# First squares added up on VectorE, and the first modulation rows loaded ahead of the last column of x

**Profile.** How to read it: one execution, slowest core, us unless ns; L and a number is a source line. 1 busy time by engine, 2 the same in 40 slices (tenths; PEclk the granted TensorE clock), 3 DMA queues, 4 the chain that set the end, 5 groups by cost and what they waited for, 6 DMA issues and landing times.

```text
span 965.3 us, 10823 instructions; the slowest of 8 cores (959.4 to 965.3 us)
## 1 busy us (share of the span) xinstructions
PE 915.5 (95%) x4046; PEld 739.2 (77%) x4046; DVE 683.7 (71%) x950; ACT 372.2 (39%) x589; POOL 155.8 (16%) x112
## 2 busy tenths in 40 slices
PE   7899999999999999999999999999999967989996
PEld 6677888777878888888888888888876743668884
DVE  0499953858778687786877768777488736469975
ACT  4224121433331423324234142331455433368873
POOL 0000038121311213112131121311245000000000
PEclk9999999999999999999999999999999987989998
DMA  8397211052340513405134051240234488039992
GB/s 263 111 292 216 85 32 57 2 155 84 109 154 22 177 63 109 153 25 193 48 107 153 32 182 63 102 147 12 77 129 157 50 227 290 1 106 335 332 328 97
DMA packets 35024, 127.31 MB, mean 132 GB/s; under 512 B 4082, under 2 KB 5274, under 8 KB 34588
## 3 DMA queue, kind: packets, MB, share of 16 engines
q1 hardware_dynamic: 33524, 123.48, 38.6%
q10 hardware_dynamic: 1032, 1.57, 1.4%
q0 software_dynamic: 416, 1.57, 0.5%
HBM read 124.51 MB, written 2.10 MB: 131 GB/s over the span
## 4 chain that ended last, share of the span: by engine, by line
PE 75%; DVE 10%; DMA 9%; issue 2%; POOL 2%; ACT 2%; DVEq 0%; POOLq 0%; ACTq 0%
PE ps L745 19%; PE ps L747 19%; PE ps L746 19%; PE ps L1194 6%; DMA line_dram<-line 3%; PE ps L752 3%; PE ps L1211 3%; DMA w_raw<-wstream_in 2%; DMA bias<-line_dram 2%; POOL acc L675 2%; DVE op_lo L1805 1%; PE ps L1131 1%; DMA late_raw<-w_modT_in 1%; PE ps L1060 1%; DVE w_lo L2215 1%
## 5 line engine op out<-in xcount | busy, mean ns | idle before, releaser
L1935 DVE SCALAR_TENSOR_TENSOR x<-ps,gate_v,x 128x512 f32<-128x512 f32 x176 | 129.3, 747 | 44.0 <-PE ps L747 43.4
L1307 ACT ACTIVATE op_hi<-s_sums 128x512 fp32r<-128x512 f32 x72 | 44.5, 628 | 199.9 <-PE ps L747 102.9
L745 PE MATMUL ps<-h_lo,op_hi 128*128 128x512 f32 x288 | 112.6, 391 | 3.0 <-DVE res L1978 1.8
L745 PE MATMUL ps<-u_lo,op_hi 128*128 128x512 f32 x288 | 112.7, 391 | 0.3 <-DVE u_lo L1990 0.3
L746 PE MATMUL ps<-h_hi,op_lo 128*128 128x512 f32 x288 | 112.1, 389 | 0.0
L747 PE MATMUL ps<-u_hi,op_hi 128*128 128x512 f32 x288 | 112.1, 389 | 0.0
L747 PE MATMUL ps<-h_hi,op_hi 128*128 128x512 f32 x288 | 112.1, 389 | 0.0
L746 PE MATMUL ps<-u_hi,op_lo 128*128 128x512 f32 x288 | 112.1, 389 | 0.0
L1805 DVE TENSOR_TENSOR op_lo<-w_raw,op_hi 128x512 fp32r<-128x512 f32 x90 | 74.8, 832 | 30.9 <-ACT op_hi L1307 29.8
L745 PE MATMUL ps<-t_lo,op_hi 128*128 128x512 f32 x216 | 84.2, 390 | 1.5 <-DVE op_lo L1805 1.2
L1805 DVE TENSOR_TENSOR op_lo<-s_sums,op_hi 128x512 fp32r<-128x512 f32 x72 | 58.0, 816 | 37.9 <-ACT op_hi L1307 37.8
(11 more groups left out here) (258 smaller groups left out, 1812.4 us busy)
## 6 DMA issues: line engine op xcount, KB each, us to landing
w_raw<-wstream_in SPq DMA_DIRECT2D x91, 512.0 KB, 4.7
raw_h<-wstream_in SPq DMA_DIRECT2D x51, 512.0 KB, 12.9
late_raw<-w_modT_in SPq DMA_DIRECT2D x48, 512.0 KB, 3.5
mod_raw<-w_modT_in SPq DMA_DIRECT2D x24, 512.0 KB, 7.1
x<-xT_in SPq DMA_DIRECT2D x8, 512.0 KB, 10.5
wo_hi<-wo_in SPq DMA_DIRECT2D x1, 3072.0 KB, 14.7
line_dram<-line ACTq DMA_DIRECT2D x1, 1536.0 KB
w_uq<-uq_in SPq DMA_DIRECT2D x1, 1024.0 KB, 7.7
```

The lines of the kernel that those rows point to most:

```text
L745: pe.matmul(psum, wh, al, start=start, stop=False, **group)
L1307: act.activation(op_hi[:, m % RING, :], op_source(i, m), ACT.Copy).then_inc(hi_split, 1)
L1935: dve.scalar_tensor_tensor(out=x[:, d, half(h)], in0=ps[:, y_bank(i, n), :], scalar=gate_v[:, 0, d:d + 1], in1=x[:, d, half(h)], op0=ALU.m ...
```

**Old kernel.**

- median of 3 runs: 967.57 us (967.39 to 1050.61)
- profiled execution: 967.53 us, of it 965.3 us from the first to the last instruction on the slowest core
- spans of the 8 cores: 959.4 to 965.3 us
- PE, DVE, ACT busy: 95%, 71%, 39% of the span
- start of the matmuls of the step: 46.4 us on the slowest core

**Reference program.**

```python
c_act = jax.nn.silu(c)
mod = c_act @ w_mod[l] + b_mod[l]           # 9 x 1024 numbers
sh1, sc1, g1, sh2, sc2, g2, sh3, sc3, g3 = jnp.split(mod, N_MOD, axis=-1)
h = modulate(rms_norm(x, norm_ffn1[l]), sh1, sc1)
#   rms_norm(x, g) = x * rsqrt(mean(x*x, -1) + EPS) * g ;  modulate = h * (1 + scale) + shift
x = x + FFN_RES_WEIGHT * g1[:, None, :] * swiglu(h, ffn1_gate[l], ffn1_up[l], ffn1_down[l])
```

**Change tried.** SyncE issues the first two modulation rows ahead of the last column of x. ScalarE squares the last column in two halves. VectorE adds the squares of columns 0 to 6 into `first_acc`, six additions of 128x1024, and then sums modulation rows 0 and 1 before it waits for the deviations; `lo_part(0)` and `lo_part(1)` each move one place back. TensorE totals `first_acc` (8 matmuls) when all six additions are done, runs two `keep_warm` instead of one, totals each half of the last column's squares (4 matmuls each, each half signalled by itself), makes the two spreads and three `keep_warm` instead of two. A square from column 4 on waits for an addition instead of a total. `first_acc` lies where `first_r` is written later.

```diff
-WARM_TOTAL, WARM_SPREAD = 1, 2
+WARM_TOTAL, WARM_SPREAD = 2, 3
...
-            for c in range(KC):
+            for c in range(KC - 1):
                 load_x(c)
-            weights_behind = {1: (0, 1), 2: (2,), 3: (3,), 11: (4,), 13: (5,), 19: (6,)}
-            for m in range(len(EARLY_MODS)):
+            load_early(0)
+            load_early(1)
+            load_x(KC - 1)
+            load_weights(0)
+            load_weights(1)
+            weights_behind = {2: (2,), 3: (3,), 11: (4,), 13: (5,), 19: (6,)}
+            for m in range(2, len(EARLY_MODS)):
...
             def first_totals():
-                for c in range(KC):
-                    pe.wait_ge(first_squared, c + 1)
-                    for h in range(NH2):
-                        mm = token_sums(r_bank(h), first_squares[:, c % SQUARE_SLOTS, half(h)], c == 0, c == KC - 1)
-                    mm.then_inc(first_totaled, 1)
+                pe.wait_ge(squares_added, KC - 2)
+                for h in range(NH2):
+                    token_sums(r_bank(h), first_acc[:, half(h)], True, False)
+                keep_warm(WARM_TOTAL)
+                for h in range(NH2):
+                    pe.wait_ge(first_squared, KC + h)
+                    token_sums(r_bank(h), first_squares[:, (KC - 1) % SQUARE_SLOTS, half(h)], False, True
+                               ).then_inc(first_totaled, 1)
...
                     if c >= SQUARE_SLOTS:
-                        act.wait_ge(first_totaled, c - SQUARE_SLOTS + 1)
-                    act.activation(first_squares[:, c % SQUARE_SLOTS, :], x[:, c, :], ACT.Square
-                                   ).then_inc(first_squared, 1)
+                        act.wait_ge(squares_added, max(c - SQUARE_SLOTS, 1))
+                    for part in (slice(0, T),) if c < KC - 1 else (half(0), half(1)):
+                        act.activation(first_squares[:, c % SQUARE_SLOTS, part], x[:, c, part], ACT.Square
+                                       ).then_inc(first_squared, 1)
                 for h in range(NH2):
-                    deviation(h, D, (first_totaled, KC))
+                    deviation(h, D, (first_totaled, h + 1))
...
+            def first_squares_added():
+                for c in range(1, KC - 1):
+                    dve.wait_ge(first_squared, c + 1)
+                    if c > 1:
+                        dve.wait_ge(squares_added, c - 1)
+                    dve.tensor_tensor(first_acc[:], first_acc[:] if c > 1 else first_squares[:, 0, :],
+                                      first_squares[:, c % SQUARE_SLOTS, :], ALU.add).then_inc(squares_added, 1)
```

More of the change, by code:

```diff
@@ L210, in build @@
         first_r = sb("first_r", [P, T], F32, acc_at)
+        first_acc = sb("first_acc", [P, T], F32, acc_at)
         late_raw = sb("late_raw", [P, D], F32, acc_at)
@@ L321, in build @@
         first_squared = sem("first_squared")
+        squares_added = sem("squares_added")
         first_totaled = sem("first_totaled")
@@ L1250, in _ @@
             first_totals()
-            keep_warm(WARM_TOTAL)
             spread(0)
@@ L1882, in first_norm @@
                     first_tile(0, half(h), ps[:, r_bank(h), :])
-                lo_part(1)
+                lo_part(0)
                 for h in range(NH2):
                     first_lo(0, half(h), h + 1)
+                lo_part(1)
                 early_modulation(2)
@@ L2302, in _ @@
                                    1.0, None, ALU.add))
+            first_squares_added()
             dve.wait_ge(c_ready, 1)
+            early_modulation(0)
+            early_modulation(1)
+            column_modulation(0)
             invert(0)
```

**Predicted.** TensorE's totals of squares bound the front (to 37.13 us), then VectorE until 55.52. Column 1 starts at 35.3 + 11.8 + 1.14 = 48.2 instead of 55.5 us: 967.5 - 7.3 = 960.2 us, range 956.8 to 962.8.

**Effect.** The edit saved 0.86% of the run time.

The changed kernel took 959.78 us (median; 957.7 to 960.23), the kernel before beside it on the same chip 967.48. The ratio is 0.9914, 95% interval [0.9899, 0.9928]: 8.3 us gained, between 7.0 and 9.8, where 7.3 were forecast (the two medians alone differ by 7.7 us). The profiled execution took 960.01 us, its slowest core is core 1 with a span of 957.8 us (spans 951.1 to 957.8, before 959.4 to 965.3). Executions in which one die ran at a lower clock are left out of every ratio here, and the later parts of the profiles of four experiments (e1, e3, e7 and e8, on cores 6 and 7) fell into that state, so that only their first 90 us are read.

A forecast was written before the change was run, and what follows sets the result against it.

The forecast's parts named there:

- The squares on VectorE: Start: six additions at about 1.2 us, five hidden between landings of x; totals of `first_acc` can start at 21.2 us.
- TensorE up to the spreads: First totals 3.43 us, `keep_warm` 3.4, second totals 3.43, then spreads; both spreads written at 35.3 us, at the low clock.
- Rival 1: Clock rises under the second totals: these and the spreads run faster, 3.0 us more gain, 957.2 us; chance 0.18.
- VectorE and the loads: Modulation rows hidden, column 1 starts at 48.2 us, 7.3 us gained; chunk 3 issued at 37.1, landed at 41.7, no cost.
- 11.8 + 1.14: Second half of `first_tt` to products of column 1: 11.8 us as before, plus 1.14 us for `lo_part(0)` now inside.
- Rivals 3 and 4: Modulation rows come too late up to 90 us, 961.4 to 965 us, 0.08; chunk 3 comes late, 968.7 us, 0.02.
- The sign given for rival 4: In the profile after, ScalarE waiting for chunk 3 at 42 us would show that chunk 3 comes late.
- rival 4: Chunk 3, its issue held behind the spreads, lands late and the kernel gets slower: 968.7 us; chance 0.02.
- the distance from there to the down products unchanged: From the products of column 1, forecast at 48.2 us, to the down products the time stays as before.
- Rival 2: Clock falls in TensorE's holes of column 0 and reaches into column 1, at most 1.7 us lost: 961.9 us; chance 0.12.

The follow-up runs named there:

- e1: The changed kernel without the two `keep_warm` ahead of the last totals; ratio to the kernel before 0.9882.
- e3: The changed kernel with two more `keep_warm` in column 0, behind TensorE's wait for the low part of chunk 3; ratio to the kernel before 0.9913.
- e7: The changed kernel with high and low parts of chunks 0 and 1 moved ahead of the deviations and diagonals; ratio to the kernel before 0.9863.
- e8: The changed kernel without `keep_warm` ahead of the last totals, splits of chunks 0 and 1 interleaved with the deviations; no ratio, mean first down product 82.4 us.
- e5: The changed kernel again, unaltered, on another chip than the result; ratio to the kernel before 0.9902.
- e4: The kernel before with only the rows' part: modulation rows 0 and 1 loaded earlier and summed ahead of the first deviation; ratio to the kernel before 0.9976.
- e6: The changed kernel with two more `keep_warm` ahead of TensorE's wait for the low part of chunk 3; ratio to the kernel before 0.9878.
- e2: The changed kernel with modulation rows 0 and 1 loaded behind all columns of x, as before; ratio to the kernel before 0.9899.
- e9b: The kernel of e8 with one `keep_warm` ahead of TensorE's wait for the low part of chunk 3; ratio to the kernel before 0.9869.
- e9: The kernel of e8 run again, unaltered, for its ratio; ratio to the kernel before 0.9877.

**Why the prediction came out as it did.**

The time was 959.8 against 960.2, but one step missed, and two clock effects of opposite sign stand behind the agreement, which is in part luck.

- *The squares on VectorE.* The totals of `first_acc` were put at 21.2 us and started at 20.8 on core 1; an addition took 1.23 us (1.22 taken from a row of the same shape), and five of six were hidden between landings, as said.
- *TensorE up to the spreads.* 3.58, 3.62, 3.21 and 3.64 us for first totals, `keep_warm`, second totals and spreads, against 3.43, 3.4, 3.43 and 3.8, 14.05 in all for 14.1. The forecast of 35.3 for the second half of `first_tt` met 34.1 to 34.8 on five cores. The 0.5 to 1.2 us of difference are the earlier start.
- *Rival 1* (the clock rises under the second totals) was given 0.18 for the kernel as a whole. It held on three of eight cores, for 2 us and not 3.0: on core 3 the clock was low again from 30.7 us, within the spreads, which took 2.85 us where the rival had 1.7. As a statement on all cores it was wrong either way; it is drawn by core and execution. The reason given against it, that most cores needed longer than 3.4 us of wide matmuls, is a misreading: in the kernel before the first loads of 0.19 us stand at 40.3 to 40.4 us on cores 2, 3, 6 and 7, 3.2 to 3.5 us after the wide matmuls began, and at 41.2 to 43.0 us on the other four. The Trainium skill, "TensorE: Matmul & The Clock Gate", Part 1 ("What's actually happening"), says that the number of matmuls which run cold varies from run to run with the phase of the gate; the trace agrees: cores 3, 6 and 7 had it in the first profile, 0, 2 and 6 in e5.
- *VectorE and the loads.* Column 1 at 47.8 on core 1, forecast 48.2; from `first_tt` 12.94 us, exactly the 11.8 + 1.14. The modulation rows were hidden, and e4 measures them alone: 2.3 us. Chunk 3 was issued at 36.7 and landed at 41.9 (37.1 and 41.7). Rivals 3 and 4 did not occur: VectorE waits for no modulation row between 38 and 95 us. The sign given for rival 4 was a poor one: ScalarE did wait for chunk 3, 3.75 us up to 41.94, and it cost nothing, since its high part was ready at 43.0 and VectorE came to the low part at 44.2.
- ***The step that failed*: "the distance from there to the down products unchanged".** It grew on every core, by 0.7 to 1.0 us and on core 1 by 2.7. Rival 2 named this mechanism, but at 0.12 and with "on most cores none did" against it. That reading counted wrongly: on four cores of before the clock had fallen already, in the hole ahead of column 0, where it is free, and these had only 0.8 us of it left at chunk 3. Of the four that had one, one fell. In the changed kernel all eight have it and all eight fell; in its repeat five. Its size was off too: up to 5.9 us at the low clock, 2.7 us lost, where 1.7 was called the most. The filler of e6, which fills the hole and changes nothing else, gives 39.0 back on all cores.

So the forecast was too late up to column 1 (by 0.4 us on core 1, by more than 2.5 on three cores) and too good behind it. The trace of core 1 shows 5.0 us gained at the first down product, others up to 9.6, and the time of the slowest core 8.3 by the ratio; before, that core was core 2, at 965.3 us. What a core does behind 90 us varies by some us between cores and executions, and I have not traced that variation; it is as large as what is left to explain.

**What to carry to other kernels.**

A stretch at the low clock that hides under another engine's work costs nothing until a change moves the two against each other: list all low stretches of all cores, with what TensorE waits for there, before calling one rare. Where TensorE stands for a known late operand, a filler put ahead of the wait, no longer than the wait, keeps the clock; put behind the wait it is a delay. Warm-up matmuls on the path have to return their own length: here 3.4 us bought 2 us on three cores of eight.

**What the chip showed that was not expected.**

- A hole of 2.25 to 2.27 us in front of chunk 3 was followed by the low clock on 27 of 40 cores (the changed kernel twice, e1, e2, e4), and on none of 16 where a filler stood in it (e6, e9b).
- In e7, e8 and e9 the hole differs by core: those of 1.93 to 1.99 us were followed by the low clock on six of six cores, those of 0.69 to 1.85 us on none of 18. Its length alone does not decide. In the kernel before, the waits of 2.6 and 2.8 us ahead of column 0 (cores 0, 1 and 5) were not followed by it and those of 3.2 to 3.5 us were. What decides in between is open.
- How long it stays low differs: the low loads of one fall spread over 2.0 to 3.5 us on most cores and over 5.4 to 5.9 us on one core of some executions, at a distance of 41.6 or 41.7 us in place of 39.0.
- Totals of one output column did not raise the clock: 27.5 us of them ran low before, and in e1 all second totals ran low. Right behind `keep_warm` they ran high on core 3, in 1.84 us for 16 records in place of 3.41, and the clock was low again from 30.7 us. On core 6 of e5 it stayed high after them.
- The chips differ by 1.2% on the same kernel (967.5 and about 979 us). Core 0 was granted 1.00 between 84 and 600 us in the result's profile and in e5 alike. The difference shows at the end: in e5 every core is granted 0.81 from 857 to 862 us on, for about 100 us, and in the result's profile, as in that of the kernel before, none is. The view by stretch, core 0 of the result, then core 0 of e5:

```profile
855.00:950.00 95.00, 87.83 (x399) 72.20 (x397) 80.78 (x79) 69.37 (x77) 0.00 (x0) 0.98 0.83 281
855.00:950.00 95.00, 93.59 (x369) 77.63 (x368) 75.52 (x70) 65.71 (x70) 0.00 (x0) 0.82 0.80 267
```

- The grant of 0.81, which lies between the two levels, came in pairs of cores: in e2 cores 2 to 7 had it from 854 to 859 us on and cores 0 and 1 never, and these two have spans of 947.5 and 951.3 us beside 961.7 to 968.1.
